# Pairs at projections 20 to 30 with four transposed slots, gate sums at 41 to 48, late keys and x rows read sooner

## The chip, the cores and the metric

One Trainium2 chip; the program runs on 8 of its cores, each computing 256 of the 2048 tokens, with no exchange between cores. The metric is the device time of the slowest core in microseconds (us). Each core has TensorE (matrix products, its loads of stationary operands shown as PEld), VectorE (DVE), ScalarE (ACT), GpSimd (POOL) and SyncE (SP), which here only issues transfers. Each of them runs its own instructions in order and waits on semaphores.

## What is computed

One layer of a decoder trunk with two parallel token mixers, all in float32. c is one vector, x is 2048 x 1024.

```python
shift, scale, gate = split(silu(c) @ w_ada + b_ada)
h = x * (1 + scale) + shift
q, k, v, z_attn, u_x, g_b, g_c, z_conv, g_A, g_B = split(h @ w_in + b_in)
# branch A: causal dilated window attention, groups (128,1), (512,4), (2048,16),
# 4 heads of 64 each, ALiBi bias; group outputs weighed by softmax of their log-sum-exp (lse)
y_A = (o * silu(z_attn)) @ w_proj_attn
# branch B: causal depthwise convolution of width 3
y_B = (g_b * conv3(g_c * u_x) * silu(z_conv)) @ w_proj_conv
m = sigmoid(g_A) * y_A + sigmoid(g_B) * y_B
out = LayerNorm(2**0.25 * x + gate * (m @ w_out + b_out))
```

## The kernel before

Every float32 product of a projection is made of three products of rounded parts: weight high by h high, weight high by h low, weight low by h high. So each 128-wide tile of weights is loaded by SP into a raw slot (two tiles to a transfer of 1 MB, five pairs of slots), rounded by ScalarE (L966, `w_hi`), and its remainder is taken by VectorE or, for some tiles, by GpSimd (L475, `w_lo`); the matmuls are L615, L617 and L620. `splits_after` says behind which item a tile is rounded, about five tiles before its use.

`plan()` writes TensorE's order as one list of items, `SEQ_PE`. ScalarE, VectorE and GpSimd walk the same list and do at each item what belongs to it, so the list also fixes their orders. The list has four parts:

- eight steps `ph` over the 1024 features, in which scale, shift and h come up and queries, late and early keys (`k2`, late is the part of 512 columns, kept in the `score` banks) and values of the second and third group are accumulated; then their last products (`q`, `k2`, `v2`) and the copies out of PSUM;
- 57 projections, numbered 0 to 56 (in the code "fills", `FILL_POS`): queries, keys and values of group 1, `ux`, `gc`, `gb` of the convolution up to projection 30, `zc` at 31 to 38, `za` at 39 and 40, then `ga` and `gm` in turn at 41 to 56. Their accumulators are three PSUM banks (`acc`), which go round over the projections and a few other items;
- between them the attention: folding (`qt`, eight blocks of the far keys' weights into the queries; even blocks write the two `score` banks, odd ones the `outp` banks, so block n waits until ScalarE and VectorE have copied block n - 2), the far group's tiles 0 to 7 (S scores, T transposition of probabilities, V product with x rows, X transposition back, using two of the accumulators) and tiles 8 to 23 in pairs (S, T, V). `S_AT`, `T_LAG` and `V_LAG` give the projection behind which each stands. ScalarE does the exponential (L972) behind the next item after S, scales one item later, and copies transposed probabilities to a slot of `prob_t` (L986, `copy_turned`);
- the products with `w_proj_conv` (`pc`), `w_proj_attn` (`pa`) and `w_out` (`out`), and the LayerNorm.

The gate of 1024 values is made by VectorE in eight sums (`condition`, L1198), each over a row block of 512 KB that SP loads into one of two buffers (`gate_w`, L550); a load waits until the sum two before it is done. The sums stand at the projections `zc` 0 to 7. The item `gate` transposes the eight columns on TensorE (L906), waits for all eight sums, and SP sends them through memory and spreads them over the partitions. The lse values go a similar way: item `lse` (L902), a copy on VectorE, out to memory and back in five small transfers ("lse" in SP's list), the groups' weights in two halves on VectorE (`weigh_groups_1`, `weigh_groups_2`) with an exponential on ScalarE between them, out again and spread by four transfers ("groups' weights" in SP's list), then the mixing (`mix`).

SP's transfers are a list too, sorted by the item behind which each may go and by a rank at the same item; SP goes through it in order and stands at each until what it waits for has come. A transfer is thus held by whatever those ahead of it wait for. In the order before, the transposed x blocks `x3t` 0 to 5 of the far group's scores come ahead of the first two blocks of x rows (`x3` 0 and 1) of its V, and the loads of the gate come between weights 26 and 30.

The lines around the gate's loads in SP's list are these:

```python
if what == "gate_w":
    sp.wait_ge(item_done, frees + 1)
    if n >= 2:
        sp.wait_ge(summed, 2 * KT + n - 1)
    sp.dma_start(gate_w[:, n % 2], w_ada_t[KT + n // 2, n % 2])
```

## Time and profile before

| | us |
|---|---|
| median of 3 runs (lowest, highest) | 386.33 (384.96, 388.27) |
| the profiled execution | 386.88 |
| its span, first to last instruction, slowest core | 385.1 |
| its cores | 378.0 to 385.1 |
| TensorE busy | 354.9 |
| VectorE busy | 254.8 |
| ScalarE busy | 210.0 |
| GpSimd busy | 62.0 |

The profile is of one execution. Times within it count from the span's first instruction; TensorE's granted clock is given as a share of full speed (1.00 is 2.4 GHz, 0.50 is 1.2 GHz). "L795" is line 795 of the kernel. A name such as `outp<-prob_t,v` gives what an instruction writes and what it reads; buffers that share memory appear under one name, as `flow` for the x blocks and the gate's rows. A busy TensorE is not one at its peak, since the ends of its matmuls are modelled.

### The profile page before, as it was taken

To read this page: it belongs to the slowest core of one execution; us is meant where nothing else is said; L and a number is where in the kernel's file an instruction comes from. 1 tells how busy PE (TensorE), PEld (TensorE's weight loads), DVE (VectorE), ACT (ScalarE), POOL (GpSimd) and SP (SyncE) were. 2 spreads that over 40 slices of the span, in tenths; PEclk is the share of its full clock that TensorE was granted. 3 is DMA by queue.
4 is the path that set the end of the run, shared out by engine and by line. 5 is a ranking of instruction groups with operands and counts; after the bars stand their busy time and mean duration, and the time that the engine had idled before them with its cause. 6 is when DMAs were issued, how large, how long until landed. Compare 5 with 4: busy or idle time off the path is not lost.

```text
span 385.1 us, 7280 instructions; the slowest of 8 cores (378.0 to 385.1 us)
## 1 busy us (share of the span) xinstructions
PE 354.9 (92%) x2843; PEld 318.7 (83%) x2843; DVE 254.8 (66%) x440; ACT 210.0 (55%) x357; POOL 62.0 (16%) x34
## 2 busy tenths in 40 slices
PE   7789989899979999999899999878999999999991
PEld 6688978788878878977678699768999999999880
DVE  4686767636842148574787646797854895867866
ACT  2466559749344354555566349765855765433711
POOL 0012213404122022041040202020211220000000
PEclk9899999999989999999999999968999999999998
DMA  8999999818999999994655386655784748745002
GB/s 206 328 321 335 329 302 335 279 29 244 255 264 259 294 306 265 277 310 161 214 160 167 111 248 245 217 171 148 230 226 172 247 183 230 277 148 192 2 0 109
DMA packets 23992, 84.68 MB, mean 220 GB/s; under 512 B 2276, under 2 KB 3220, under 8 KB 23832
## 3 DMA queue, kind: packets, MB, share of 16 engines
q1 hardware_dynamic: 23816, 84.17, 69.9%
q8 instruction: 23, 0.38, 0.4%
q14 instruction: 9, 0.07, 0.1%
q10 hardware_dynamic: 144, 0.07, 0.1%
HBM read 83.15 MB, written 1.08 MB: 219 GB/s over the span
## 4 chain that ended last, share of the span: by engine, by line
PE 60%; DMA 15%; DVE 11%; ACT 6%; issue 3%; SPq 3%; DVEq 0%; ACTq 0%
PE acc L615 13%; PE acc L617 12%; PE acc L620 12%; DMA w_raw<-in_w_all 9%; DMA flow<-in_x_t 6%; PE score L718 4%; PE score L944 3%; PE outp L770 2%; PE acc L896 2%; PE acc L883 1%; PE outp L944 1%; PE acc L667 1%; DVE flow L1198 1%; DVE xr L1175 1%; DVE wide L1354 1%
## 5 line engine op out<-in xcount | busy, mean ns | idle before, releaser
L475 DVE TENSOR_TENSOR w_lo<-w_raw,w_hi 128x1024 fp32r<-128x1024 f32 x63 | 82.6, 1321 | 49.9 <-ACT w_hi L966 49.3
L966 ACT CAST w_hi<-w_raw 128x1024 fp32r<-128x1024 f32 x83 | 85.8, 1047 | 47.6 <-DMA w_raw<-in_w_all 22.6
L475 POOL TENSOR_TENSOR w_lo<-w_raw,w_hi 128x1024 fp32r<-128x1024 f32 x21 | 51.5, 2455 | 201.9 <-ACT w_hi L966 201.9
L615 PE MATMUL acc<-h_hi,w_hi 128*128 128x256 f32 (+2 forms) x432 | 67.1, 300 | 0.0
L615 PEld LDWEIGHTS acc<-h_hi,w_hi 128*128 128x128 f32 x432 | 57.7, 196 | 9.3 <-issue 8.6
L617 PE MATMUL acc<-h_lo,w_hi 128*128 128x256 f32 (+2 forms) x432 | 62.9, 290 | 0.0
L620 PE MATMUL acc<-h_hi,w_lo 128*128 128x256 f32 (+2 forms) x432 | 61.4, 285 | 0.0
L617 PEld LDWEIGHTS acc<-h_lo,w_hi 128*128 128x128 f32 x432 | 57.9, 196 | 0.0
L620 PEld LDWEIGHTS acc<-h_hi,w_lo 128*128 128x128 f32 x432 | 56.6, 192 | 0.0
L972 ACT ACTIVATE prob<-prob,neg_m 128x128 f32<-128x128 f32 (+2 forms) x24 | 10.9, 456 | 44.8 <-DVE neg_m L1252 44.8
L718 PE MATMUL score<-flow,wide 128*64 128x128 f32 x256 | 16.8, 286 | 3.7 <-DMA flow<-in_x_t 3.7
L718 PEld LDWEIGHTS score<-flow,wide 128*64 128x64 f32 x256 | 14.8, 143 | 5.1 <-issue 5.0
L604 POOL CAST h_lo<-lr 128x384 fp32r<-128x384 f32 x8 | 10.0, 1255 | 49.6 <-DVE lr L1172 49.6
L1175 DVE SCALAR_TENSOR_TENSOR xr<-u,cols,xr 128x256 f32<-128x256 f32 x16 | 16.0, 1000 | 0.6
L1133 ACT ACTIVATE wide<-acc,cols 128x256 f32<-128x256 f32 x16 | 7.6, 474 | 16.1 <-PE acc L620 16.1
L770 PE MATMUL outp<-flow,prob_t 128*64 128x512 f32 x64 | 15.5, 605 | 0.0
L1198 DVE CUSTOM_DVE_ANT_0 flow<-flow,c_row,cols 128x1024 f32<-128x1024 f32 x10 | 14.6, 1456 | 0.9 <-DMA flow<-in_w_ada_t 0.9
L667 PE MATMUL acc<-cv_hi,w_hi 128*128 128x256 f32 x48 | 8.3, 314 | 6.2 <-ACT cv_hi L1013 6.2
L1354 DVE TENSOR_SCALAR wide<-acc,mod 128x128 f32<-128x128 f32 x32 | 10.9, 405 | 4.7 <-PE acc L883 4.7
L1172 DVE TENSOR_TENSOR lr<-xr,cv_hi 128x768 fp32r<-128x768 f32 (+1 forms) x16 | 13.2, 822 | 0.7 <-ACT cv_hi L1013 0.6
L667 PEld LDWEIGHTS acc<-cv_hi,w_hi 128*128 128x128 f32 x48 | 6.7, 205 | 7.8 <-ACT cv_hi L1013 4.7
L1098 ACT ACTIVATE wide<-acc,mod 128x128 f32<-128x128 f32 x32 | 12.0, 455 | 1.8 <-PE acc L883 1.7
(199 smaller groups left out, 586.2 us busy)
## 6 DMA issues: line engine op xcount, KB each, us to landing
w_raw<-in_w_all SPq DMA_DIRECT2D x40, 1024.0 KB, 7.3
flow<-in_x_t SPq DMA_DIRECT2D x16, 512.0 KB, 7.5
flow<-in_x SPq DMA_DIRECT2D x16, 512.0 KB, 6.8
wide<-in_w_ada_t SPq DMA_DIRECT2D x12, 512.0 KB, 14.1
flow<-in_w_ada_t SPq DMA_DIRECT2D x12, 512.0 KB, 6.2
w_raw<-in_w_all SPq DMA_DIRECT2D x8, 512.0 KB, 15.1
xr<-in_xt_ext SPq DMA_DIRECT2D x8, 384.0 KB, 13.0
wide<-in_x_own SPq DMA_DIRECT2D x1, 1024.0 KB, 10.7
```

The lines of the kernel that those rows point to most:

```text
L475: tt_op(raw_tile(t, w_lo), raw_tile(t, w_raw), hi_tile(t).bitcast(F32), ALU.subtract).then_inc(done, 1)
L615: nc.tensor.matmul(to, w[0](k), x[0](k), start=(first and k == 0), stop=False, skip_group_check=True)
L617: nc.tensor.matmul(to, w[0](k), x[1](k), start=False, stop=False, skip_group_check=True)
L620: mm = nc.tensor.matmul(to, w[1](k), x[0](k), start=False, stop=(last and k == n - 1), skip_group_check=True)
L667: return nc.tensor.matmul(to, toks if u.values else w, w if u.values else toks, start=(first_of_bank and k == 0 and step == 0), stop=(k == ...
L718: mm = nc.tensor.matmul(to[r * HEAD:(r + 1) * HEAD, 0:J3], qx[:, k, 2 * a + r], x3t_in[:, r, k], start=(k == 0), stop=(k == KT - 1), skip_ ...
L770: mm = nc.tensor.matmul(outp[r * R3:(r + 1) * R3, half], pt[:, r * R3:(r + 1) * R3], x3_in[:, r, half * 512:(half + 1) * 512], start=True, ...
L944: mm = nc.tensor.matmul(y_ps[tt][half], toks, (hi, hi, lo)[step][:, half * 512:(half + 1) * 512], start=(k == 0 and step == 0), stop=(k == ...
L966: nc.scalar.copy(hi_tile(t), raw_tile(t, w_raw)).then_inc(hi_done, 1)
L1175: return nc.vector.scalar_tensor_tensor(out=o, in0=a, scalar=s, in1=b, op0=op0, op1=op1)
L1198: nc.vector.tensor_tensor_reduce(out=w, in0=w, in1=c_row[:], scale=1.0, scalar=b, op0=ALU.mult, op1=ALU.add, accum_out=to).then_inc(summed, 1)
L1354: nc.vector.tensor_scalar(px_rows(it.a, k), src[:, j * P:(j + 1) * P], mod[:, k:k + 1], mod[:, KT + k:KT + k + 1], ALU.mult, ALU.add).then ...
```

## The change

- Transposed probabilities get four slots in place of two (`PT_ROOM`), in memory that the former padding held. V of a pair stands five projections behind S, before four.
- The pairs' S stand at projections 20, 21, 23, 24, 26, 27, 29, 30, before at 20, 22, ... 34.
- The gate's eight sums stand at projections 41 to 48, before at 31 to 38; the loads of their rows follow them in SP's list, and with them the loads of the LayerNorm rows. The item `gate` stands at 50, before at 43. The first load waits are as before.
- `lse` stands at 38, before at 42, and what hangs on it moves along: the halves of the groups' weights at 43 and 45 (47 and 49), the mixing at 51 to 53 (54 to 56). The scaled x and bias are made at `pc` 1, before at `gm` 3.
- The late keys are finished and copied ahead of the second group's queries and of the early keys; folding waits for the late keys alone.
- Folding blocks stand behind projections 0 to 3 as 1, 2, 2, 3, before as 1, 1, 3, 3.
- The first two blocks of x rows are loaded behind projection 0, before behind the second far score.

In SP's list as the changed plan sorts it, these now follow each other: weights 30 (behind 38), "lse" (39), weights 31 (40), weights 32 and gate rows 2 (42), rows 3 (43), weights 33 and rows 4 (44), rows 5 (45), weights 34, rows 6 and "groups' weights" (46), rows 7 (47), weights 35 (48), LayerNorm rows (49), weights 36 (50), "gate" (gate item), weights 37.

```diff
--- before.py
+++ after.py
@@ -50,6 +50,7 @@
 LATE = EXT - EARLY
 X_ROOM, H_ROOM = 4, 2
 PROB_ROOM = 4
+PT_ROOM = 4
 I3 = OWN // DIL3
 J3 = SEQ // DIL3
 R3 = HPG * I3
@@ -83,24 +84,27 @@
 
 
 Item = namedtuple("Item", "kind a b w")
-T_LAG, V_LAG, V_LAG_PAIR = 3, 5, 4
+T_LAG, V_LAG = 3, 5
 NATT = 24
 
+SUM_AT = [41 + f for f in range(8)]
+
 WARM_FIRST, WARM = 5, 12
 
-LSE_AT = 42
-
-GATE_AT = 43
-
-MIX_AT = [LSE_AT + 12 + g for g in range(3)]
+LSE_AT = 38
+
+GATE_AT = 50
+
+MIX_AT = [LSE_AT + 13 + g for g in range(3)]
 
 TAIL = 4
 QUARTERS = 4
 
 G3_TILES, G1_TILES, G2_TILES = range(0, 8), range(8, 16), range(16, 24)
 PAIRS = range(G1_TILES.start, NATT, 2)
-S_AT = {a: 4 + 2 * a if a in G3_TILES else 20 + (a - G1_TILES.start) for a in (*G3_TILES, *PAIRS)}
-QT_AT = {0: (0,), 1: (1,), 2: (2, 3, 4), 3: (5, 6, 7)}
+PAIRS_AT = (20, 21, 23, 24, 26, 27, 29, 30)
+S_AT = {a: 4 + 2 * a for a in G3_TILES} | dict(zip(PAIRS, PAIRS_AT))
+QT_AT = {0: (0,), 1: (1, 2), 2: (3, 4), 3: (5, 6, 7)}
 
 
 def tiles_of(item):
@@ -119,8 +123,8 @@
     nat = lambda t: ("in", t)
     last = [("ks", KT - 1)]
     seq = [Item("ph", k, 0, [("ks", k)]) for k in range(KT)]
-    seq += [Item("q", g, hp, last) for g in (2, 1) for hp in range(KA)]
-    seq += [Item("k2", hp, 1, last) for hp in range(KA)] + [Item("k2", hp, 0, last) for hp in range(KA)]
+    seq += [Item("q", 2, hp, last) for hp in range(KA)] + [Item("k2", hp, 0, last) for hp in range(KA)]
+    seq += [Item("q", 1, hp, last) for hp in range(KA)] + [Item("k2", hp, 1, last) for hp in range(KA)]
     seq += [Item("v2", bank, 0, last) for bank in range(3)]
 
     fills = [Item("q", 0, hp, [nat(hp)]) for hp in range(KA)]
@@ -140,7 +144,7 @@
             if f == S_AT[a] + T_LAG:
                 seq.append(Item("T", a, 0, []))
         for a in S_AT:
-            if f == S_AT[a] + (V_LAG if a in G3_TILES else V_LAG_PAIR):
+            if f == S_AT[a] + V_LAG:
                 seq.append(Item("V", a, 0, []))
         for a in G3_TILES:
             if f == S_AT[a] + V_LAG + 1:
@@ -173,6 +177,7 @@
 FILLS = ("q", "k", "v1", "ux", "gc", "gb", "zc", "za", "ga", "gm")
 FILL_POS = [n for n, it in enumerate(SEQ_PE) if it.kind in FILLS and not (it.kind == "q" and it.a)]
 WHOLE = ("kb", "o3")
+SUM_POS = [FILL_POS[f] for f in SUM_AT]
 
 TILES, LAST_USE, SPLIT = [], [], []
 for _t in [("ks", k) for k in range(KT)] + [("in", 0), ("in", 1), ("kt", 0), ("kt", 1)]:
@@ -330,10 +335,10 @@
 
         with ExitStack() as same_place:
             prob = sb("prob", [P, PROB_ROOM, 2 * P], F32, same_place)
-            prob_t = sb("prob_t", [P, 2, 2 * P], F32, same_place)
+            prob_t = sb("prob_t", [P, PT_ROOM, 2 * P], F32, same_place)
         o_hi = sb("o_hi", [P, KA, OWN], F32R)
         o_lo = sb("o_lo", [P, KA, OWN], F32R)
-        sb("rest_of_prob", [P, 2 * 2 * P])
+        sb("rest_of_prob", [P, 4 * 2 * P])
 
         q3_hi, q3_lo = o_hi, o_lo
         bias = sb("bias", [P, 2 * 2 * P])
@@ -509,10 +514,10 @@
                     jobs.append((freed_at(pair), 0, "weights", pair))
                 for r in range(DIL3):
                     jobs.append((POS["S", r // 2 - 1, 0] if r >= 2 else -1, 1, "x3t", r))
-                    jobs.append((POS["V", r // 2 - 1, 0] if r >= 2 else POS["S", 1, 0], 2, "x3", r))
+                    jobs.append((POS["V", r // 2 - 1, 0] if r >= 2 else POS["q", 0, 0], 2, "x3", r))
                 for i in range(KT):
-                    jobs.append((POS["zc", i - 2, 0] + 1 if i >= 2 else POS["V", G3_TILES.stop - 1, 0], 3, "gate_w", i))
-                jobs.append((max(POS["V", NATT - 2, 0], POS["zc", KT - 1, 0] + 1), 3, "ln_rows", 0))
+                    jobs.append((FILL_POS[SUM_AT[i - 2]] + 1 if i >= 2 else POS["V", G3_TILES.stop - 1, 0], 3, "gate_w", i))
+                jobs.append((max(POS["V", NATT - 2, 0], FILL_POS[SUM_AT[KT - 1]] + 1), 3, "ln_rows", 0))
                 jobs.append((POS["o3", 0, 0], 3, "rows", 0))
                 jobs.append((POS["gate", 0, 0] + 1, 5, "gate", 0))
                 jobs.append((FILL_POS[LSE_AT + 8], 5, "groups' weights", 0))
...
@@ -850,7 +855,7 @@
                             pe.wait_ge(qt_act, it.a - 1)
                             pe.wait_ge(qt_dve, it.a - 1)
                         elif it.a == 0:
-                            pe.wait_ge(k2_ready, 4)
+                            pe.wait_ge(k2_ready, KA)
                         else:
                             pe.wait_ge(v2_ready, 2)
                         t, hp = it.w[it.b], it.b
@@ -979,11 +984,11 @@
 
                 def copy_turned(a):
                     wait_item(act, "T", a, 0)
-                    if a >= 2:
-                        wait_item(act, "V", a - 2, 0)
+                    if a >= PT_ROOM:
+                        wait_item(act, "V", a - PT_ROOM, 0)
                     n = P if a in G3_TILES else 2 * P
                     room = 0 if a in G3_TILES else a % 2 * 2 * P
-                    nc.scalar.copy(prob_t[:, a % 2, 0:n], turn[:, room:room + n]).then_inc(pt_ready, 1)
+                    nc.scalar.copy(prob_t[:, a % PT_ROOM, 0:n], turn[:, room:room + n]).then_inc(pt_ready, 1)
 
                 def take_o(g):
 
@@ -1053,7 +1058,7 @@
                         rows = k2[:, it.a, :, 0:K2E] if it.b else k2[:, it.a, :, K2E:K2]
                         nc.scalar.activation(rows, of.rearrange("p (r n) -> p r n", r=DIL2), ACT.Identity, bias=col(C_BIN + ATT_T + 2 + it.a)).then_inc(k2_ready, 1)
                         if n == POS["k2", KA - 1, 1]:
-                            act.wait_ge(k2_ready, KA)
+                            act.wait_ge(k2_ready, 2 * KA)
                             act.sem_inc(acc_free[2], 1)
                     if it.kind in ("k", "v1"):
                         if it.kind == "k":
@@ -1390,9 +1395,9 @@
                         tt_op(cv[:, it.a], cv[:, it.a], sg[:], ALU.mult).then_inc(cv_ready, 1)
                     if it.kind == "zc" and it.a or n == FILL_POS[FILL_POS.index(POS["zc", KT - 1, 0]) + 1]:
                         conv_lo(it.a - 1 if it.kind == "zc" else KT - 1)
-                    if it.kind == "zc":
-
-                        f = it.a
+                    if n in SUM_POS:
+
+                        f = SUM_POS.index(n)
                         dve.wait_ge(gw_in[f % 2], 16 * (f // 2 + 1))
                         condition(gate_w[:, f % 2], col(C_ADA + 2 * KT + f), gate_c[:, f:f + 1])
                     if n == FILL_POS[LSE_AT - 2]:
@@ -1409,7 +1414,7 @@
                         weigh_groups_1()
                     if n == FILL_POS[LSE_AT + 7]:
                         weigh_groups_2()
-                    if it.kind == "gm" and it.a == KT // 2 - 1:
+                    if it.kind == "pc" and it.a == 1:
 
                         dve.wait_ge(gate_in, 16)
                         dve.wait_ge(rows_in, 32)
```

## Rows read from the trace of the kernel before

**Rows 1.** The page's first line: span, instructions, spread of the cores.
```profile
span 385.1 us, 7280 instructions; the slowest of 8 cores (378.0 to 385.1 us)
```

**Rows 2.** Busy time by stretch: us, engines (count), granted clock, DMA share, GB/s.
```profile
181.00:212.00 31.00, 28.02 (x211) 22.73 (x211) 24.66 (x59) 18.89 (x46) 7.19 (x3) 1.00 0.58 186
...
241.00:274.00 33.00, 28.80 (x240) 25.97 (x239) 26.79 (x57) 21.67 (x45) 2.58 (x1) 0.84 0.60 191
...
310.00:366.00 56.00, 56.00 (x425) 54.11 (x424) 43.05 (x53) 28.00 (x34) 2.41 (x1) 1.00 0.51 165
```

**Rows 3.** The chain that ended last, in projection 42: start, us, what.
```profile
282.86 0.96 PE acc L615 x8
```

**Rows 4.** Waits of TensorE by reason: us in total, times, longest.
```profile
PE outp L795 <- ACT prob_t L986: 4.2, 2, 3.1
...
PE score L718 <- DMA flow<-in_x_t: 3.7, 3, 2.0
```

**Rows 5.** Timeline of TensorE, first folding product: start, us, instruction, [idle before].
```profile
68.95 0.39 PE L865 MATMUL score<-o_hi,w_hi 64*128 64x256 f32 x2 [1.37 <-issue]
```

**Rows 6.** Timeline of VectorE, copy of folding block 0.
```profile
73.38 1.17 DVE L1328 TENSOR_SCALAR wide<-score,mod 128x256 f32<-128x256 f32 x2
```

**Rows 7.** Timeline of TensorE, far scores of tiles 2 and 3.
```profile
110.89 3.00 PE L718 MATMUL score<-flow,wide 128*64 128x128 f32 x32 [1.98 <-DMA flow<-in_x_t]
...
123.34 1.97 PE L718 MATMUL score<-flow,wide 128*64 128x128 f32 x32
```

**Rows 8.** Timeline of TensorE: projection 20, then two pairs' value products.
```profile
186.76 1.22 PE L615 MATMUL acc<-h_hi,w_hi 128*128 128x258 f32 x8
...
252.41 1.71 PE L795 MATMUL outp<-prob_t,v 64*64 64x64 f32 x16 [3.06 <-ACT prob_t L986]
...
263.99 1.12 PE L795 MATMUL outp<-prob_t,v 64*64 64x64 f32 x16 [1.11 <-ACT prob_t L986]
```

**Rows 9.** Busy time by stretch, columns as in rows 2, after the longer wait.
```profile
255.00:257.00 2.00, 2.00 (x10) 2.00 (x11) 2.00 (x2) 0.28 (x1) 1.63 (x1) 0.50 0.88 285
```

**Rows 10.** Timeline of VectorE, the first pair's second score tile.
```profile
187.51 0.42 DVE L1248 CUSTOM_DVE_ANT_0 prob<-score,bias 128x256 f32<-128x256 f32 x1
```

**Rows 11.** Timeline of VectorE, a weight remainder and a gate sum.
```profile
241.24 1.22 DVE L475 TENSOR_TENSOR w_lo<-w_raw,w_hi 128x1024 fp32r<-128x1024 f32 x1
...
256.83 1.27 DVE L1198 CUSTOM_DVE_ANT_0 flow<-flow,c_row,cols 128x1024 f32<-128x1024 f32 x1
```

**Rows 12.** Timeline of SP's queue: LayerNorm row, weights, lse, weights, groups' weights, weights.
```profile
278.41 0.33 SPq L565 DMA_DIRECT2D flow<-in_ln_g  x1
...
280.01 6.14 SPq L522 DMA_DIRECT2D w_raw<-in_w_all  x2
...
286.20 1.51 SPq L584 DMA_DIRECT2D lse_d<-k  x1
...
295.03 0.40 SPq L522 DMA_DIRECT2D w_raw<-in_w_all  x1
...
315.02 0.28 SPq L576 DMA_DIRECT2D wt_d<-k  x1
...
319.25 30.45 SPq L522 DMA_DIRECT2D w_raw<-in_w_all  x7
```

**Rows 13.** The line that loads gate rows: time from issue to landing.
```profile
DMA to landing us min/median/max: 4.5/5.1/7.9
```

**Rows 14.** DMA issues from 280 to 281 us: KB each, us to landing.
```profile
w_raw<-in_w_all SPq DMA_DIRECT2D x1, 1024.0 KB, 9.9
```

**Rows 15.** Timeline of VectorE: groups' weights, first half's ends, second half's start.
```profile
297.48 0.59 DVE L1172 TENSOR_TENSOR v<-v,crow 4x256 f32<-4x256 f32 x1
...
299.30 3.68 DVE L1172 TENSOR_TENSOR k<-v,k 4x256 f32<-4x256 f32 x3
...
309.79 0.85 DVE L1172 TENSOR_TENSOR k<-k 4x256 f32<-4x256 f32 x2
```

**Rows 16.** Timeline of GpSimd, a weight remainder.
```profile
299.26 2.40 POOL L475 TENSOR_TENSOR w_lo<-w_raw,w_hi 128x1024 fp32r<-128x1024 f32 x1 [9.04 <-ACT w_hi L966]
```

More of the change, by code:

```diff
@@ L761, in weigh_far @@
                     pe.wait_ge(pt_ready, a + 1)
-                    pt = prob_t[:, a % 2]
+                    pt = prob_t[:, a % PT_ROOM]
                     if a:
@@ L785, in weigh_pair @@
                                 mm = nc.tensor.matmul(o1_ps[head_rows(par), first:first + P], v1[:, b + c, feats[par]],
-                                                      prob_t[:, par, c * P:(c + 1) * P], start=(c == 0), stop=(c == 1),
+                                                      prob_t[:, (a + par) % PT_ROOM, c * P:(c + 1) * P], start=(c == 0), stop=(c == 1),
                                                       skip_group_check=True)
@@ L795, in weigh_pair @@
                                 mm = nc.tensor.matmul(o2_ps[head_rows(par), first:first + Q2], v2[0:keys, rho, c, feats[par]],
-                                                      prob_t[0:keys, par, c * P + r * Q2:c * P + (r + 1) * Q2], start=(c == 0),
+                                                      prob_t[0:keys, (a + par) % PT_ROOM, c * P + r * Q2:c * P + (r + 1) * Q2], start=(c == 0),
                                                       stop=(c == 1), skip_group_check=True)
```

## The prediction

> **What bounds the kernel now.** I read the page's span first [rows 1]: 385.1 us on the slowest core, in an execution of 386.88 us, so 1.8 us lie around it; the median of the runs shown is 386.33, 0.55 below. Then TensorE's busy time by stretch [rows 2]: from 310 to 366 it is busy for 56.00 of 56 us, so a projection there costs its matmuls, three blocks of 0.96 us [rows 3], and nothing can be won. From 181 to 212 it is busy for 28.02 of 31 us, from 241 to 274 for 28.80 of 33, at a mean granted clock of 0.84. Last its waits [rows 4]: the longest by reason are the pairs' value products on transposed probabilities (4.2 us in two waits) and far scores on x rows (3.7 in three). So the end is set by TensorE, and what can be won lies before 274 us. I write "projection f" for the f-th of the 57 and E42 for the end of projection 42; a projection takes 2.88 us, so E41 = E42 - 2.9 and E50 = E42 + 23.0.
>
> **Late keys, folding in blocks 1,2,2,3.** Before, the first folding product starts 1.37 us late [rows 5], behind the late-key copies; they now come ahead of group 1's queries and projection 0 covers them, so 1.4 us go. Two later folding waits of 0.7 us on PSUM copies become one, so 0.7 more goes. Against that, block 2 now follows block 1 directly. It uses block 0's bank, which VectorE copies out from 73.38 to 74.55 [rows 6], after projection 1's weight remainder, both where they were. TensorE, having started block 0 at 68.95 - 1.37 = 67.6, is ready at 72.4 (1.0 for block 0, 2.9 for projection 1, 0.9 for block 1) and waits 2.2. That is 0.1 more than the 2.1 won: I take 0, with 1.5 either way, as a clock drop could follow the wait.
>
> **x rows sooner.** The first 1 MB of x rows is issued after projection 0 instead of between the third x-transposed pair and its landing. The third far score waited 1.98 us and then ran 3.00 instead of 1.97 [rows 7]: 3.0 us, if the x rows behind it were what held the pair. Bounds 0 (the weights behind it do the same) and 3.5 (the next projection warms sooner too). I take 3.0, as the pair's two halves were issued together and only one was late. On SP the 1 MB now goes ahead of three weight pairs and two x-transposed pairs; it falls into the folding stage, where TensorE waits for no transfer. By the slowest row, 2 MB in 11.5 us [rows 14], it could hold the weights behind it for 6 us; they are first rounded after folding, some 20 us later, so it costs nothing here.
>
> **Pairs at 20 to 30, lag 5, four slots.** T is 3 projections behind S as before; V is 5 instead of 4, which the two extra slots allow. Waits on copied probabilities of 3.06 and 1.11 us [rows 8] should go, and the gate sums leave VectorE's stretch with the last pairs. With them goes the low clock: 0.16 x 33 = 5.3 us were not granted in that stretch [rows 2] (0.50, the level of 1.2 GHz, in part of it [rows 9]); I count 4.0, as a part fell into the idle time. The 3.0 us idle from 181 to 212 go too, as V of the first pair no longer follows one projection after the last far V. New waits: S of the second pair needs the first pair's scores read, at 187.51 + 0.42 = 187.9 [rows 10], and TensorE is there at 186.8 [rows 8]: 1.1. Its softmax then stands ahead of projection 22's copy on ScalarE, and projection 23 needs that bank (X takes the other two): VectorE needs 1.9 us more for that pair's scores and ScalarE 1.5 for its exponentials and the copy, so about 2.2 us. Sum: 4.2 + 4.0 + 3.0 - 3.3 = 7.9, say 8; bounds 5 (each new wait doubled by a clock drop) and 11 (none).
>
> So TensorE reaches E42 some 11 us sooner, with 8 to 14 as bounds.
>
> **Gate sums at 41 to 48, gate at 50.** Here the change pays. A sum is 1.3 us and a weight remainder 1.2 on VectorE [rows 11]. The rows of sums 0 and 1 are loaded long before; those of sum n, 512 KB in one of two buffers, are issued by SP only after sum n-2. TensorE's gate item waits for all eight sums, and before it came long after them. Three things are in line.
> First, SP. Its "lse" job holds it from 286.20 to 295.03, 8.8 us [rows 12]. Now it stands ahead of two weight pairs. lse is copied about 2.3 us behind projection 38 (its products are ahead on VectorE; an estimate), so SP is free at E42 - 11.5 + 2.3 + 8.8 = E42 - 0.4. It then issues a 1 MB weight pair, at E42 another, and at E42 + 0.9 the rows of sum 2. Alone, such rows land 4.5 us after issue at best and 7.9 at worst [rows 13]; behind other transfers, 2 MB issued from 278.41 [rows 12] were all in at 280.01 + 9.9 = 289.9 [rows 14], 11.5 us. Here 2.5 MB stand together: sum 2's rows land at L = E42 + 10.5 (bounds 5.4 and 14; 10.5 is the row's 11.5 from E42 - 0.4, with the half megabyte more set against a queue that is emptier ahead).
> Second, VectorE, which runs in order: sum 2 (1.3), the first half of the groups' weights, a remainder (1.2), sum 3 (1.3), a remainder (1.2), sum 4 (1.3), the second half. The first half took from 297.48 to 302.98 [rows 15], 5.5 us, of which the last three operations took 3.68, started with a GpSimd remainder of 2.40 [rows 16]; at the others' 0.6 us each they are 1.8, so 3.6. The second half goes from 309.79 [rows 15] to 315.02 [rows 12], 5.2. Together 15.1: L + 15.1.
> Third, SP again: "groups' weights" stands between the rows of sums 6 and 7 and waits for that second half; it holds SP from 315.02 to 319.25 [rows 12], 4.2 us. Only then sum 7's rows are issued, 6 us to land among the broadcasts (between 4.5 and 7.9), then 1.3. Sum 7 ends at L + 15.1 + 4.2 + 6 + 1.3 = L + 26.6 = E42 + 37.1.
> TensorE would be at the gate at E50 = E42 + 23.0: 14.1 us late, and all of projections 51 on is queued behind. That is 9.0 with L = 5.4 and 17.6 with L = 14. After idle time the clock is low: 3.06 us of idle time brought 0.50 [rows 8, 9], and the wait of 1.98 us cost 1.0 in its own products [rows 7]; I take 2.0, between 1 and 3. On the way ScalarE also waits, at projection 44, for the first half (L + 4.9), with projection 45's sigmoid behind it, whose bank projection 48 needs; TensorE would lose some 5 us there, but inside the 14.1. The rest that moves (lse, the mixing of the groups, the scaled x and bias now behind the second convolution product) is VectorE work under projections that TensorE fills, and stays at nothing. What is late next on SP (pairs 35 and 36, LayerNorm rows) has time, since TensorE stands too.
> A GpSimd overlap moves this sum. Where VectorE's products met a GpSimd remainder they lost 1.9 us [rows 15, 16]. The Trainium skill (SBUF — State Buffer, Who interferes with whom) says that a VectorE instruction with two SBUF inputs fully blocks against a GpSimd instruction that reads SBUF. By my row the remainder of this stretch falls where VectorE is waiting and costs nothing; by the rule, should it start ahead of the three products, the whole comes out 1.9 us later.
>
> **Sum.** 386.9 - 11 + 14.1 + 2.0 = 392.0 against the profiled execution, 391.4 against the median: 391.4 us, slower by 1.3%.
>
> **Rivals.**
> Sum 2's rows land fast (faster than before). Place: the wait for its rows at projection 43. Alone and at best they land in 4.5 us, so L = 5.4; the gate is 9.0 late, at a clock cost of 1: 386.3 - 11 + 10 = 385.3 us, and 383 with the better gain of 13. It decides at L + 3.6 + 2 = 11, so L = E42 + 5.4: below it the change wins. For it: the median of such landings is near the best [rows 13]. Against it: those had one other transfer beside them, not two.
> The pairs gain little. ScalarE's order (softmax ahead of copies that free banks) costs a bank wait at each of the pairs that came closer, 3 us in all with their clock drops, and the x rows win nothing: 386.3 - 5 + 16 = 397 us. For it: ScalarE waits on VectorE's maxima; against it: TensorE has other work between most pairs.
> The change doesn't do what it says at one place: folding in new blocks only moves the wait. That is in the sum, at 0.
>
> **Chances.** Forecast, 388 to 395 us, 0.5; fast rows, 382 to 388, 0.3; little gain, 395 to 399, 0.15; a gate wait longer than the bound, over 399, 0.05. The range that leaves out no more than 2 in 10 is 383 to 397; the forecast's own is 388 to 395. One per cent, about what a measurement of this kernel can tell from no change, is 3.9 us, so 390.2 and 382.5 divide: slower, 0.3 of the forecast's 0.5 and the last two cases, 0.5; same, 0.2 of the forecast and 0.13 of the fast rows, 0.33; faster, the rest of the fast rows, 0.17.
>
> **What would show it.** Right: TensorE waiting at the gate transposition on VectorE's gate sums for over 5 us, SP waiting ahead of sum 7's rows for the groups' weights, VectorE waiting on gate rows at projection 43; no wait on copied probabilities of over 1 us; a stretch to projection 38 that is shorter by about 11 us. Wrong: gate sums that end before projection 50 does, pairs that still wait, or the gate item with no idle time before it.

## The result, and the profile after

The changed kernel is slower: 397.05 us at the median of four runs (391.93 to 415.71) against 386.05 for the kernel before on the same chip, and a ratio of 1.0213 (95% interval 1.0156 to 1.0269), some 8 us. In two of the four executions, the profiled one among them, cores of one die ran at a lower clock than the others; the ratio goes by the other two (391.93 and 394.85), the rows below are those of core 4, on the undisturbed die, and the means by stages leave such cores out.

TensorE's waits by reason on core 4 of the changed kernel (us in total, times, longest), where [rows 4] had prob_t and x rows on top:

```profile
PE turn L911 <- DVE gate_c L1203: 8.9, 1, 8.9
...
PE score L870 <- issue: 2.4, 1, 2.4
...
PE acc L620 <- ACTq L1124: 1.8, 1, 1.8
PE acc L620 <- ACTq L1140: 1.8, 1, 1.8
PE score L723 <- DMA flow<-in_x_t: 1.6, 2, 0.8
PE score L737 <- DVE top_s L1253: 1.2, 1, 1.2
```

Busy time by stretch, columns as in [rows 2]:

```profile
64.00:92.00 28.00, 24.95 (x194) 23.34 (x194) 14.95 (x24) 16.94 (x30) 4.77 (x2) 0.88 0.59 192
...
241.00:274.00 33.00, 33.00 (x300) 31.57 (x297) 19.49 (x36) 22.88 (x40) 4.91 (x3) 1.00 0.37 129
300.00:312.00 12.00, 3.26 (x28) 3.06 (x26) 6.47 (x9) 3.29 (x5) 2.56 (x1) 0.79 0.64 188
```

The stretch from 241 to 274 us, 28.80 of 33 us at 0.84 in [rows 2], is now full at the level of 2.4 GHz. The hole is elsewhere: at the gate. TensorE there, and at the three other new waits (start, us, instruction, idle before):

```profile
75.23 0.58 PE L870 MATMUL score<-o_hi,w_hi 64*128 64x256 f32 x2 [2.39 <-issue]
...
188.29 0.70 PE L737 MATMUL score<-k,q 64*128 64x256 f32 x4 [1.17 <-DVE top_s L1253]
194.75 1.22 PE L620 MATMUL acc<-h_hi,w_hi 128*128 128x258 f32 x8 [1.82 <-ACTq L1124]
...
294.37 1.22 PE L620 MATMUL acc<-h_hi,w_hi 128*128 128x256 f32 x8 [1.79 <-ACTq L1140]
...
312.16 0.38 PE L911 MATMUL turn<-consts,gate_c 128*8 128x128 f32 x1 [8.89 <-DVE gate_c L1203]
312.37 2.05 PE L620 MATMUL acc<-h_hi,w_hi 128*128 128x256 f32 x8
314.22 1.91 PE L622 MATMUL acc<-h_lo,w_hi 128*128 128x256 f32 x8
315.92 1.66 PE L625 MATMUL acc<-h_hi,w_lo 128*128 128x256 f32 x8
317.42 1.12 PE L620 MATMUL acc<-h_hi,w_hi 128*128 128x256 f32 x8
```

VectorE ahead of it (sum 2 at 286.15, the first half from 287.36, sum 4, the second half to 300.50, the last sum at 310.81), then SP:

```profile
286.15 1.28 DVE L1203 CUSTOM_DVE_ANT_0 flow<-flow,c_row,cols 128x1024 f32<-128x1024 f32 x1 [6.67 <-DMA flow<-in_w_ada_t]
...
287.36 0.60 DVE L1177 TENSOR_TENSOR v<-v,crow 4x256 f32<-4x256 f32 x1
...
294.24 1.28 DVE L1203 CUSTOM_DVE_ANT_0 flow<-flow,c_row,cols 128x1024 f32<-128x1024 f32 x1
...
295.44 0.85 DVE L1177 TENSOR_TENSOR k<-k 4x256 f32<-4x256 f32 x2
...
298.10 2.40 DVE L1177 TENSOR_TENSOR k<-k 4x256 f32<-4x256 f32 x3
...
301.80 1.28 DVE L1203 CUSTOM_DVE_ANT_0 flow<-flow,c_row,cols 128x1024 f32<-128x1024 f32 x1
...
310.81 1.28 DVE L1203 CUSTOM_DVE_ANT_0 flow<-flow,c_row,cols 128x1024 f32<-128x1024 f32 x1 [5.38 <-DMA flow<-in_w_ada_t]
```

```profile
268.77 0.39 SPq L589 DMA_DIRECT2D lse_d<-k  x1
...
273.10 5.50 SPq L527 DMA_DIRECT2D w_raw<-in_w_all  x2
278.71 2.73 SPq L555 DMA_DIRECT2D flow<-in_w_ada_t  x2
...
300.59 0.28 SPq L581 DMA_DIRECT2D wt_d<-k  x1
302.17 2.64 SPq L584 DMA_DIRECT2D k<-wt_d  x4
304.91 0.54 SPq L555 DMA_DIRECT2D flow<-in_w_ada_t  x1
```

E42 is 278.02 on this core. Sum 2's rows land at 286.15, which is L = E42 + 8.1. Sum 5, at 301.80, comes only after the second half of the groups' weights; it frees the buffer for sum 7's rows at 303.0. SP is through with the groups' weights and asks for these rows at 304.91, and the last sum starts at 310.81. TensorE then runs its next three blocks in 5.05 us (312.37 to 317.42) in place of 2.88.

Where the time went, by stages of TensorE's work. Each number is the mean over eight cores (over cores 2 to 7 for the changed kernel, 0 to 5 for halves_later, one of the runs below), from the first instruction of the stage in the timeline to that of the next: folding from projection 0 to the first far score (so with the wait of [rows 5]), far scores to the first pair's scores, pairs to E42, then E42 (counted at 2.88 us a projection from the lse item) to the first product with w_out:

| us | before folding | folding | far tiles | pairs to E42 | E42 to w_out | rest |
|---|---|---|---|---|---|---|
| before | 64.8 | 27.6 | 85.8 | 103.8 | 69.3 | 30.2 |
| changed | 63.8 | 30.2 | 84.5 | 97.1 | 82.0 | 30.2 |
| sums_31 | 64.9 | 29.6 | 84.7 | 97.6 | 70.7 | 30.3 |
| gate_54 | 64.8 | 29.2 | 85.9 | 97.4 | 76.4 | 30.3 |
| rows_first | 63.3 | 29.2 | 84.1 | 97.3 | 80.3 | 30.3 |
| halves_later | 64.3 | 28.9 | 84.7 | 96.9 | 86.6 | 30.3 |
| fold_old | 64.8 | 26.2 | 85.1 | 97.0 | 82.3 | 30.2 |
| x_late | 64.5 | 29.3 | 86.4 | 97.2 | 82.2 | 30.2 |
| slots_only | 63.0 | 27.7 | 85.0 | 103.7 | 69.4 | 30.2 |
| place_only | 64.4 | 27.7 | 85.8 | 102.1 | 71.9 | 30.2 |
| pairs_only | 63.0 | 27.9 | 84.5 | 97.2 | 71.8 | 30.2 |
| tail_old | 63.3 | 26.2 | 84.5 | 97.8 | 71.6 | 30.3 |
| tail_40 | 63.4 | 26.2 | 85.5 | 98.8 | 69.4 | 30.2 |
| lse38_slack | 63.3 | 26.2 | 84.8 | 97.9 | 69.6 | 30.2 |

The first column and the far tiles differ by 1 to 2 us between kernels that do the same there, so smaller differences in them say nothing.

### The profile page after: what moved, and what is told of

Same layout as the page of the kernel before. It is cut to its first block, busy times and chain, and to the rows that moved or that the text cites. A ratio compares the mean times of both kernels' runs of the same rounds, so it can differ in the third digit from the quotient of the medians.

```text
span 397.5 us, 7274 instructions; the slowest of 8 cores (385.2 to 397.5 us)
## 1 busy us (share of the span) xinstructions
PE 361.3 (91%) x2843; PEld 324.8 (82%) x2843; DVE 248.2 (62%) x440; ACT 205.3 (52%) x353; POOL 63.0 (16%) x34
## 3 DMA queue, kind: packets, MB, share of 16 engines
HBM read 83.15 MB, written 1.08 MB: 212 GB/s over the span
## 4 chain that ended last, share of the span: by engine, by line
PE 64%; DMA 14%; DVE 10%; ACT 5%; issue 3%; SPq 3%; DVEq 0%; ACTq 0%
PE acc L620 14%; PE acc L622 13%; PE acc L625 12%; DMA w_raw<-in_w_all 8%; DMA flow<-in_w_ada_t 4%; PE score L723 4%; PE score L949 3%; PE outp L775 3%; PE acc L901 2%; DVE xr L1180 2%; DMA flow<-in_x_t 2%; PE outp L949 2%; PE acc L672 2%; DVE k L1177 1%; ACT w_hi L971 1%
## 5 line engine op out<-in xcount | busy, mean ns | idle before, releaser
L620 PE MATMUL acc<-h_hi,w_hi 128*128 128x256 f32 (+2 forms) x432 | 66.7, 299 | 5.1 <-ACTq L1140 3.2
L622 PE MATMUL acc<-h_lo,w_hi 128*128 128x256 f32 (+2 forms) x432 | 63.4, 291 | 0.0
L1203 DVE CUSTOM_DVE_ANT_0 flow<-flow,c_row,cols 128x1024 f32<-128x1024 f32 x10 | 12.8, 1282 | 16.2 <-DMA flow<-in_w_ada_t 16.2
L609 POOL CAST h_lo<-lr 128x384 fp32r<-128x384 f32 x8 | 11.2, 1396 | 48.3 <-DVE lr L1177 48.3
L723 PE MATMUL score<-flow,wide 128*64 128x128 f32 x256 | 15.7, 276 | 1.0 <-DMA flow<-in_x_t 1.0
L723 PEld LDWEIGHTS score<-flow,wide 128*64 128x64 f32 x256 | 13.8, 137 | 2.3 <-issue 2.0
L672 PE MATMUL acc<-cv_hi,w_hi 128*128 128x256 f32 x48 | 9.7, 313 | 5.9 <-DVE w_hi L1225 3.6
L672 PEld LDWEIGHTS acc<-cv_hi,w_hi 128*128 128x128 f32 x48 | 8.0, 205 | 8.0 <-issue 4.0
L1177 DVE TENSOR_TENSOR lr<-xr,cv_hi 128x768 fp32r<-128x768 f32 (+1 forms) x16 | 11.0, 688 | 0.7 <-ACT cv_hi L1018 0.6
```

Source lines behind the costliest of these rows:

```text
L620: nc.tensor.matmul(to, w[0](k), x[0](k), start=(first and k == 0), stop=False, skip_group_check=True)
L622: nc.tensor.matmul(to, w[0](k), x[1](k), start=False, stop=False, skip_group_check=True)
L672: return nc.tensor.matmul(to, toks if u.values else w, w if u.values else toks, start=(first_of_bank and k == 0 and step == 0), stop=(k == ...
L723: mm = nc.tensor.matmul(to[r * HEAD:(r + 1) * HEAD, 0:J3], qx[:, k, 2 * a + r], x3t_in[:, r, k], start=(k == 0), stop=(k == KT - 1), skip_ ...
L1177: return nc.vector.tensor_tensor(o, a, b, op)
L1203: nc.vector.tensor_tensor_reduce(out=w, in0=w, in1=c_row[:], scale=1.0, scalar=b, op0=ALU.mult, op1=ALU.add, accum_out=to).then_inc(summed, 1)
```

## The experiments

Ratios are to the kernel before on the same chip, with the 95% interval. The runs were made on several chips, on which the kernel before took 383.7 to 389.0 us, so kernels are compared by their ratios and by the stages above; the changed kernel stands at 1.0213 (1.0156 to 1.0269).

### The gate's place

**sums_31.** The sums and the gate back where they were.

```diff
-SUM_AT = [41 + f for f in range(8)]
+SUM_AT = [31 + f for f in range(8)]
-GATE_AT = 50
+GATE_AT = 43
```

> The changed kernel with the gate's sums back at projections 31 to 38 and the gate back at projection 43; all else stays changed. Theory: TensorE waits 9 to 11 us at the gate because the rows of sums 3 to 8 land one after the other behind projections 41 to 48 and VectorE reaches the sums late, and it then runs three projections at 1.2 GHz (2.2 us) and waits 1.8 us at projection 48. With the sums ten projections sooner all of that goes: some 14 us less than the changed kernel, 379 to 382 us, and no wait on gate_c over 1 us. Rival, the lateness is one of the DMA queues in general (the rows of the gate compete with the weights wherever they stand): a wait on gate_c of over 4 us stays, at the earlier place, and the time is 387 to 392 us. Rival, the time is lost in the attention (pairs and folding) and the wait at the gate hides other waits that then come up: 391 to 395 us.

385.49 us, ratio 0.9944 (0.9904 to 0.9984): 2.7% below the changed kernel, some 10 us; from E42 to w_out it needs 70.7 us where the changed kernel needs 82.0, and no wait on gate_c is left. The place of the sums, with the gate that waits for them, is what made the change slower, and undoing it alone turns the sign. It falls short of the 14 expected: waits for a bank stay behind the gate (1.8 us here on core 4; two of 1.6 on core 2, where VectorE stood 7.55 us for the lse row ahead of the first):

```profile
PE acc L620 <- ACTq L1140: 1.8, 1, 1.8
```

```profile
286.54 0.60 DVE L1177 TENSOR_TENSOR v<-v,crow 4x256 f32<-4x256 f32 x1 [7.55 <-DMA v<-lse_d]
...
296.14 1.08 DVE L1177 TENSOR_TENSOR k<-k 4x256 f32<-4x256 f32 x3
```

**gate_54.** The gate's transposition behind projection 54.

```diff
-GATE_AT = 50
+GATE_AT = 54
-if it.kind == "pc" and it.a == 1:
+if it.kind == "pc" and it.a == 5:
```

> The changed kernel with the gate's transposition moved from projection 50 to 54, and the scaling of the own rows that needs it moved from the output product 1 to 5; the sums stay at 41 to 48. Theory: the last sum ends 11 us after an undisturbed projection 50, and a projection takes 2.9 us for three, so four projections (3.9 us) of other work let 4 us of the wait go, and 7 stay if the rest is still the same: 389 to 391 us. If the weights' halves on VectorE are what holds the sums, the wait shrinks by just these 4 us. Rival, the wait is made by something that follows the gate's own place (its transposition or its bank): it stays 9 us at the new place and the time is unchanged, 393 to 396 us. Rival, enough projections stand between for the chain to catch up wholly: 381 to 384 us.

389.25 us, ratio 1.0043 (1.0007 to 1.0078): within the theory's band, 1.7% below the changed kernel. But the band was met by luck, and what stays of the lateness does not stay at the gate. Core 2, TensorE's wait and VectorE's timeline:

```profile
PE acc L625 <- DVE w_lo L480: 4.0, 1, 4.0
```

```profile
310.60 1.28 DVE L1203 CUSTOM_DVE_ANT_0 flow<-flow,c_row,cols 128x1024 f32<-128x1024 f32 x1 [7.04 <-DMA flow<-in_w_ada_t]
```

Four projections are 11.5 us of work (at 2.88 each, not the 3.9 that the expectation counted), enough for the gate. Then TensorE stands for a weight remainder, which on VectorE comes behind the last sum, and that waits 7.04 us for its rows. So the gate item only made visible that VectorE and the rows were late: of the 12.7 us that the changed kernel loses behind E42, 7.1 stay.

**rows_first.** The gate's rows ahead of weights that may go at the same step.

```diff
-jobs.append((FILL_POS[SUM_AT[i - 2]] + 1 if i >= 2 else POS["V", G3_TILES.stop - 1, 0], 3, "gate_w", i))
+jobs.append((FILL_POS[SUM_AT[i - 2]] + 1 if i >= 2 else POS["V", G3_TILES.stop - 1, 0], -1, "gate_w", i))
```

> The changed kernel with one order turned: where SyncE may ask for the rows of the gate and for the weights of a projection at the same step, the rows are asked for first. Theory: the rows of sum 2 land 8.1 us after projection 42, of which 2 to 3 is the queue of weights ahead of them; 1 to 3 us of the wait on gate_c go, and 391 to 393 us result. Rival, the order on SyncE plays no part since VectorE's halves end last: the wait and the time stay within 1 us of the changed kernel.

389.51 us, ratio 1.0108 (1.0062 to 1.0153). The stage from E42 on is 1.7 us shorter, in the 1 to 3 that the theory expected, and the rest of the difference lies in stages that this edit does not touch. But the wait on gate_c, which was to shrink, did not (9.5 us on core 4); the 1.8 us at projection 48 went instead.

**halves_later.** The groups' weights behind the gate.

```diff
-MIX_AT = [LSE_AT + 13 + g for g in range(3)]
+MIX_AT = [54, 55, 56]
-jobs.append((FILL_POS[LSE_AT + 8], 5, "groups' weights", 0))
+jobs.append((FILL_POS[54], 5, "groups' weights", 0))
-if n == FILL_POS[LSE_AT + 6]:
+if n == FILL_POS[52]:
     act.wait_ge(gap_ready, 1)
-if n == FILL_POS[LSE_AT + 5]:
+if n == FILL_POS[51]:
     weigh_groups_1()
-if n == FILL_POS[LSE_AT + 7]:
+if n == FILL_POS[53]:
     weigh_groups_2()
```

> The changed kernel with sums and gate where the change put them (41 to 48, 50), but the two halves of the groups' weights on VectorE at projections 51 and 53 instead of 43 and 45, their exponential at 52, their rows asked for after 54 and the mixing at 54 to 56. Theory: half of the gate's lateness is VectorE's and SyncE's order: the halves (3.3 and 5.1 us) stand ahead of the sums, and SyncE is held by the groups' rows until 300.6 us. With them behind the gate the sums follow the landing of their rows alone and the wait on gate_c is under 4 us: 384 to 388 us. Rival, the rows' landing alone sets the gate (each pair of rows is only asked for when a sum two before is done, 4.5 to 8 us each): the wait stays 7 to 9 us and the time is 391 to 395 us, or more, as the mixing then is late.

399.19 us, ratio 1.0350 (1.0301 to 1.0399): slower still. The first half of the theory holds, the second falls. The gate is reached 6.8 us sooner after the lse item than in the changed kernel (38.4 against 45.2, means as in the table), so the halves did hold the sums; but the mixing now comes before its weights. Core 4, TensorE's waits and VectorE's timeline:

```profile
PE acc L620 <- DVE wide L1177: 6.0, 1, 6.0
...
PE turn L911 <- DVE gate_c L1203: 3.0, 1, 3.0
```

```profile
327.17 0.69 DVE L1177 TENSOR_TENSOR flow<-k,flow 128x512 f32<-128x512 f32 x1 [8.93 <-DMA k<-wt_d]
```

### The folding and the x rows

**fold_old.** The blocks as before, the keys still read sooner.

```diff
-QT_AT = {0: (0,), 1: (1, 2), 2: (3, 4), 3: (5, 6, 7)}
+QT_AT = {0: (0,), 1: (1,), 2: (2, 3, 4), 3: (5, 6, 7)}
```

> The changed kernel with the folded scores' blocks again as 1, 1, 3, 3; the order in which the keys are read stays. Theory: folding as 1, 2, 2, 3 put a stop of 2.4 us into TensorE's first folding product of the second step, and the granted clock after it is 0.88 in 64 to 92 us on some cores where it was 1.00; on undisturbed cores the stretch from the first fold to the first score takes 29.4 to 31.1 us where it took 27.6. With the old blocks it returns to 27.6 us: 2 to 3 us less in all, 391 to 393 us. Rival, the blocks are neutral (forecast: 1.4 and 0.7 won, 2.2 lost) and the clock there falls by chance or by the key order: the stretch stays at 29 to 31 us and the time is within 1 us of the changed kernel.

392.25 us, ratio 1.0114 (1.0049 to 1.0179), 1.0% below the changed kernel, though the two intervals overlap; the stage itself is clear. Folding takes 26.2 us on all eight cores, below the 27.6 expected: the key order wins 1.4 us against before, and the blocks 1, 2, 2, 3 cost 3.2 to 4.9 against that (29.4 to 31.1 in the changed kernel). The granted clock of this stretch on core 4, 0.88 in the changed kernel, is full here:

```profile
69.00:94.00 25.00, 23.67 (x220) 21.88 (x221) 14.52 (x23) 18.30 (x31) 5.82 (x3) 1.00 0.67 217
```

**x_late.** The first two x row blocks as before.

```diff
-jobs.append((POS["V", r // 2 - 1, 0] if r >= 2 else POS["q", 0, 0], 2, "x3", r))
+jobs.append((POS["V", r // 2 - 1, 0] if r >= 2 else POS["S", 1, 0], 2, "x3", r))
```

> The changed kernel with the first two x rows of group 3 asked for where they were before (after the second far score instead of after the first projection of the queries). Theory: these rows then land 2 to 3 us after TensorE wants them at the third far score, as before; a wait of 1 to 3 us on x comes back there, and the time is 1 to 3 us above the changed kernel. Rival, the wait at the far scores is given by the weights' queue or by the folding that precedes it, not by these rows: no wait comes back and the time is within 0.7 us of the changed kernel.

396.28 us, ratio 1.0235 (1.0157 to 1.0314), which the intervals don't tell from the changed kernel. On the slowest core the far scores wait 6.4 us for the transposed x blocks, but a kernel with the new order (tail_40, below) has 4.6 on one core; the far tiles' mean is 86.4 us against 84.5, hardly more than kernels with one order differ by. Whether these rows won anything stays open; these stages show no more than 2 us.

### The pairs

**slots_only, place_only, pairs_only.** The kernel before with four slots (first diff, and the slot indices that go with it), with the places (second diff), and with both.

```diff
-prob_t = sb("prob_t", [P, 2, 2 * P], F32, same_place)
+prob_t = sb("prob_t", [P, PT_ROOM, 2 * P], F32, same_place)
-if a >= 2:
-    wait_item(act, "V", a - 2, 0)
+if a >= PT_ROOM:
+    wait_item(act, "V", a - PT_ROOM, 0)
```

```diff
-T_LAG, V_LAG, V_LAG_PAIR = 3, 5, 4
+T_LAG, V_LAG = 3, 5
-S_AT = {a: 4 + 2 * a if a in G3_TILES else 20 + (a - G1_TILES.start) for a in (*G3_TILES, *PAIRS)}
+PAIRS_AT = (20, 21, 23, 24, 26, 27, 29, 30)
+S_AT = {a: 4 + 2 * a for a in G3_TILES} | dict(zip(PAIRS, PAIRS_AT))
```

> The kernel before with four slots of transposed probabilities in place of two, and nothing else: the pairs stay at projections 20, 22, 24 to 34, their values four projections after the scores. Theory: the wait of a pair's values on prob_t (4.2 to 5.2 us in two places, with the low clock behind them) comes from ScalarE reaching the copy only shortly before the values, that is from the spacing of four projections, not from a lack of slots; the slots alone then change nothing, 385 to 387 us, both waits stay, and the gain of pairs_only (0.991 of the kernel before) is one of the places. Rival, the copy waited for a slot: then the waits go with the slots alone, 7 us between the last third product and projection 42 are won, and the time is that of pairs_only, 381 to 383 us.

> The kernel before with the pairs' new places alone (20, 21, 23, 24, 26, 27, 29, 30, values five projections after the scores) and still two slots of transposed probabilities; with slots_only and pairs_only it makes the square of the two parts. Theory: the gain is one of the places, but the places need the slots: of two pairs that follow each other by one projection, the second's copy must wait with two slots until the first's values are read, one projection before its own values, and ScalarE stands with the casts and banks of the projections behind it; four such places at 1 to 2 us each, 4 to 7 us of the 7 won, so 382 to 385 us on this scale of the kernel before (383.7), and waits on ScalarE's banks or prob_t at projections 25 to 35. Rival, the copy comes in time with two slots as well (with four, it ends 2 us ahead of the first pair's values): then the slots are worth nothing anywhere and the time is that of pairs_only, 0.991 of the kernel before, 379 to 381 us on this scale.

> The kernel before with one part of the change alone: four slots of transposed probabilities and the pairs at projections 20, 21, 23, 24, 26, 27, 29, 30, values five projections after the scores. Theory: this is the part that wins. The two waits on prob_t (4.2 us on core 4) and the low clock after them (4 us) go, idle time in 181 to 212 us goes (3 us), and 1.1 to 1.2 us at the second pair's score and 1.8 us at projection 23 come: from the last third product to projection 42 the core needs 64 us where it needed 71 to 74, so some 7 us less than the kernel before, 378 to 381 us. Rival, the pairs gain only with the keys and rows read sooner: 384 to 386 us. Rival, the 7 us won ahead of projection 42 are given back behind it (rows and weights late at the sums): 382 to 385 us with new waits after 275 us.

| | ratio | pairs to E42, us |
|---|---|---|
| before | 1 | 103.8 |
| slots_only (384.28 us) | 1.0003 (0.9971 to 1.0035) | 103.7 |
| place_only (389.37, before 388.96) | 1.0026 (0.9999 to 1.0054) | 102.1 |
| pairs_only (382.12) | 0.9914 (0.9884 to 0.9944) | 97.2 |

Neither part wins time by itself (the places alone win 1.7 us ahead of E42 and lose 2.6 behind it); together they win 6.6 us ahead of E42. So slots_only was right that the slots alone change nothing, but the gain is not one of the places alone, as it had concluded. With the slots alone the waits on prob_t stay (core 7):

```profile
PE outp L796 <- ACT prob_t L987: 5.2, 2, 3.1
```

With the places alone they go from TensorE, but ScalarE stands at the copies until TensorE has read the slot, and a bank comes late. ScalarE's waits from 178 to 280 us on core 7, then one of TensorE's:

```profile
ACT prob_t L987 <- PE outp L786: 6.2, 2, 3.5
ACT prob_t L987 <- PE outp L796: 5.1, 2, 2.7
```

```profile
PE acc L616 <- ACTq L1102: 2.2, 1, 2.2
```

The theory of pairs_only put it too low (378 to 381 us): it gives 2.5 of its 6.6 us back behind E42, which its second rival had foreseen (core 5):

```profile
PE acc L617 <- DVE wide L1174: 2.6, 1, 2.6
...
PE acc L622 <- DVE w_lo L477: 1.9, 1, 1.9
```

### Versions that beat both

**tail_old.** The changed kernel's pairs, key order and x rows; blocks, sums, gate, lse row and mixing as before.

```diff
-SUM_AT = [41 + f for f in range(8)]
-LSE_AT = 38
-GATE_AT = 50
-MIX_AT = [LSE_AT + 13 + g for g in range(3)]
-QT_AT = {0: (0,), 1: (1, 2), 2: (3, 4), 3: (5, 6, 7)}
-if it.kind == "pc" and it.a == 1:
+SUM_AT = [31 + f for f in range(8)]
+LSE_AT = 42
+GATE_AT = 43
+MIX_AT = [LSE_AT + 12 + g for g in range(3)]
+QT_AT = {0: (0,), 1: (1,), 2: (2, 3, 4), 3: (5, 6, 7)}
+if it.kind == "gm" and it.a == KT // 2 - 1:
```

> The changed kernel with everything after the pairs as before (sums at 31 to 38, row for the weights of the groups read after projection 42, gate at 43, scaling at the last gm projection, mixing 12 later) and the folded blocks 1, 1, 3, 3. What stays of the change is the pairs, the key order and the x rows. Theory: with sums at 31 to 38 alone the time is 0.994 of the kernel before, and what is left against it are 1.8 to 3.2 us of waits for the bank of a projection where the exponentials and the weights of the groups now stand next to the gate, and the 3 to 4 us that the old blocks win; both go, so about 4 us less than sums_31 by the blocks and 1 to 3 by the waits: 377 to 381 us. Rival, the earlier row (38) is itself worth something: then this kernel is 382 to 385 us.

379.17 us, ratio 0.9849 (0.9811 to 0.9887). It still gives 2.3 us back behind E42. On core 7, from 270 to 325 us, VectorE stands at the mixing for the groups' weights (waits), and TensorE behind it for a bank (3.1 us):

```profile
DVE flow L1177 <- DMA k<-wt_d: 5.5, 1, 5.5
```

**tail_40** starts that chain two projections sooner against the mixing; **lse38_slack** keeps the row at 38 and gives the chain slack on both sides.

First diff tail_40, second lse38_slack, both against tail_old:

```diff
-LSE_AT = 42
-MIX_AT = [LSE_AT + 12 + g for g in range(3)]
+LSE_AT = 40
+MIX_AT = [LSE_AT + 14 + g for g in range(3)]
```

```diff
-LSE_AT = 42
-MIX_AT = [LSE_AT + 12 + g for g in range(3)]
+LSE_AT = 38
+MIX_AT = [LSE_AT + 16 + g for g in range(3)]
-jobs.append((FILL_POS[LSE_AT + 8], 5, "groups' weights", 0))
+jobs.append((FILL_POS[LSE_AT + 10], 5, "groups' weights", 0))
-if n == FILL_POS[LSE_AT + 5]:
+if n == FILL_POS[LSE_AT + 7]:
     weigh_groups_1()
-if n == FILL_POS[LSE_AT + 7]:
+if n == FILL_POS[LSE_AT + 9]:
     weigh_groups_2()
...
```
The exponential between the halves moves by two projections as well.

> As tail_old (0.985 of the kernel before), with the chain of the groups' weights two projections sooner against the fills: row after projection 40 instead of 42, everything of it up to the rows' request two sooner, the mixing still at 54 to 56. Theory: what tail_old gives back behind the gate (68.6 us on the mean from the gate to the output product, up to 72.9, where 66.3 are the least) is VectorE standing 5.5 us for the landing of the rows of the groups' weights at the mixing, by which TensorE waits 2.5 to 3.1 us for a bank and runs at 1.2 GHz after it; two projections are 5.8 us, so the wait goes: 66.3 to 67 us there and 376 to 378 us in all. Rival, the wait is one of VectorE's total work in this stretch, not of the landing: the stretch stays at 68 to 69 us and the time at 379 to 380 us.

> The changed kernel's early row (after projection 38), with sums at 31 to 38, gate at 43 and the old folded blocks, but the two halves of the groups' weights at projections 45 and 47 instead of 43 and 45, their exponential at 46, their rows asked for after 48, mixing at 54 to 56. Theory: in sums_31 the two halves reach VectorE and ScalarE while the row of the log sums is still on its way (VectorE stands 7.6 us for it), and ScalarE behind it gives a bank back late (1.6 to 2.3 us on TensorE, twice); with two projections more on either side both waits go: 66.3 to 67 us from the gate to the output product, 376 to 378 us in all. Rival, the early row collides with the gate's sums and weights on SyncE whatever the slack: 68 us there and 379 to 382 us, behind tail_40.

tail_40: 376.94 us, ratio 0.982 (0.976 to 0.9879). From the gate to w_out every core takes 66.3 us, as every core of the kernel before does; in its place the lse item waits 1.6 us on VectorE:

```profile
PE turn L907 <- DVE lse L1177: 1.6, 1, 1.6
```

lse38_slack: 377.41 us, ratio 0.9802 (0.9739 to 0.9866), 66.7 us there on the mean (68.5 on core 6, where 1.7 us of the wait for a bank stay). Both theories hold in the main, and the two kernels can't be told apart: some 2% below the kernel before and 4% below the changed one.

## Why the prediction came out as it did

391.4 us and slower by 1.3% was forecast; the ratio says 2.1%, from executions of 391.93 and 394.85 us. The turn that decides, the gate late for TensorE, is shown by sums_31. The size is a sum of two terms that were both too large, in opposite directions: E42 came 6.4 us sooner instead of 11 (outside its bounds of 8 to 14; 1.0 of the 6.4 lies before projection 0, where kernels with one order read 63.3 to 64.9), and E42 to w_out took 12.7 us more instead of 16.1. The errors, 4.6 and 3.4 us, largely cancel, so that the total came near is in part luck.

These are means over cores. The prediction read core 5, the slowest before, whose far tiles (88.9 us) and pairs (104.5) were longer than the means (85.8 and 103.8). Against it, core 4 of the changed kernel shows 3.2 us more for folding, 3.3 less for the far tiles, 7.9 less for the pairs and 13.3 more from E42 to w_out.

**Folding, forecast 0 with 1.5 either way: the step that failed.** The new wait was sized well (2.39 us against 2.2) and so was the key order (1.4). What was set at nothing is the clock behind the wait: 0.88 on cores 2, 4 and 6 and 0.94 on 3, 5 and 7 in the stretch that stood at 1.00. The stage lost 2.6 us on the mean (1.8 to 3.5); the prediction named the drop, and left it in a bound that was too narrow. On core 4 the waits of the stage grew by only 0.3 us (2.39 and 0.66 for 1.37 and two of 0.67), but the projection behind the wait took 6.56 us in place of 4.36. Before on core 5, then changed on core 4:

```profile
73.83 1.66 PE L615 MATMUL acc<-h_hi,w_hi 128*128 128x384 f32 x8
...
78.19 0.39 PE L865 MATMUL score<-o_hi,w_hi 64*128 64x256 f32 x2
```

```profile
76.81 2.93 PE L620 MATMUL acc<-h_hi,w_hi 128*128 128x384 f32 x8
...
83.37 0.39 PE L870 MATMUL outp<-o_hi,w_hi 64*128 64x256 f32 x2
```

With the same blocks and a wait of 2.3 to 2.5 us, the clock stayed full on cores 0, 3 and 5 of gate_54, and there the stage took 27.8 to 28.0 us, so the 0 holds where the clock does not fall. Core 5 of gate_54:

```profile
64.00:92.00 28.00, 25.04 (x220) 23.38 (x219) 17.17 (x26) 19.50 (x34) 4.79 (x2) 1.00 0.70 232
```

**x rows, forecast 3.0.** The far tiles' stage is 1.3 us shorter, and x_late doesn't tell this from chance. By the means the term was too large; the bound of 0 and 3.5 holds.

**Pairs, forecast 8 (5 to 11).** 6.7 us. The waits on prob_t and the low clock behind them went as counted; the two new waits came at 1.17 and 1.82 us where 1.1 and 2.2 were forecast. That the places need the slots is shown by slots_only, place_only and pairs_only together.

**SP's list, forecast 8.8 us at "lse" and L = E42 + 10.5.** The job held SP for 4.3 us (268.77 to 273.10), and the weights were under way sooner: L = E42 + 8.1, between the forecast and the fast case (5.4). Why the job was shorter is not shown; the DMA engines were less busy in the 6 to 7 us ahead of it (a share of 0.49 in place of 0.88). The rival of the fast rows wanted 5.4 or less to turn the sign, so it fell.

**VectorE's chain, forecast 15.1.** From L to the end of the second half 14.4 us (286.15 to 300.50); the halves took 3.3 and 5.1 against 3.6 and 5.2. Here halves_later shows that they are in the way of the sums. That SP stands at the groups' weights ahead of sum 7's rows was right too: 4.4 us (300.50 to 304.91) where 4.2 was forecast. What the sum does not say is that the buffer comes free only at 303.0, behind sum 5, so without this stand 1.9 us would be won and not 4.2. Sum 7 ended at E42 + 34.1, not 37.1, and 2.4 of these 3.0 us are those of L; the gate was 11.1 us late, not 14.1. TensorE spent 1.8 us of it at projection 48 (some 5 forecast) and 8.89 at the gate.

**The clock behind the gate, forecast 2.0:** 2.2 (5.05 against 2.88). The rival of little gain (397) fell with the pairs' 6.7 us: of its bank waits only the one in the sum came. But E42's 6.4 us lie nearer its 5 than the forecast's 11: of the 4.6 us missing, 2.6 are the folding's, 1.7 the x rows' and 1.3 the pairs', less the 1.0 ahead of projection 0.

**VectorE beside GpSimd.** A weight remainder on GpSimd ran from 297.15 to 299.56 in the changed kernel:

```profile
297.15 2.41 POOL L480 TENSOR_TENSOR w_lo<-w_raw,w_hi 128x1024 fp32r<-128x1024 f32 x1 [14.75 <-ACT w_hi L971]
```

The three products that end the second half started at 298.10 and took 2.40 us there, against 1.08 in the row of sums_31. By the Trainium skill (SBUF — State Buffer, Who interferes with whom) a VectorE instruction with two SBUF inputs is blocked against a GpSimd instruction that reads SBUF; the trace agrees with the rule, at 1.3 us. The prediction looked for this overlap in the first half only. The second half had it before as well, so that the 5.2 read there held it unnoticed, and the 5.1 agrees with it partly by luck. VectorE and GpSimd, before:

```profile
312.45 2.48 DVE L1172 TENSOR_TENSOR k<-k 4x256 f32<-4x256 f32 x3
```

```profile
311.58 2.41 POOL L475 TENSOR_TENSOR w_lo<-w_raw,w_hi 128x1024 fp32r<-128x1024 f32 x1 [9.91 <-ACT w_hi L966]
```

## What to carry to other kernels

Work that an idle-looking engine does for a later meeting point must be followed through every in-order list it passes: here the gate's sums lay on VectorE behind two halves of another chain, and their rows on SP behind that chain's transfers, and TensorE, made 6.7 us faster ahead of it, met them late. When one stage becomes faster, a chain of round trips through memory stays as long in microseconds, so count its slack anew in microseconds, not in projections: two projections more took the slowest core's way from the gate to w_out from 72.9 to 66.3 us. And price a new wait on TensorE with the clock behind it, not by its own length.

## What was not expected of the hardware

The same wait of about 2.4 us in the folding brought different clocks on different cores of one execution: the mean granted clock from 64 to 92 us was 0.88 on three cores and 0.94 on three others of the changed kernel, and the stage took 29.4 to 31.1 us, while it took 26.2 to 26.3 on all eight without that wait. In gate_54, with the same folding, the clock of three cores did not fall at all. What decides between the three is not shown.
